# Merging the dilated groups tile by tile, turning the merged tiles a block sooner, and moving VectorE's lower weight parts behind a block

## What was changed

Three things are moved; no instruction is added or dropped. The arithmetic of the merge stays at its step, but its four tiles (three scalings and two additions each, on VectorE) are put behind one block each, at the four late steps from MERGE_AT + 1 on: two in the aq slot, two in the gate slot. The merged tiles are turned in blocks 3 to 6 of the gate slot and no longer in blocks 4 to 7; the tiles of the other branch keep theirs. VectorE's split of a unit, which stood right behind the half that frees its buffer, is put behind the first block of the half that follows, all through the second block; ScalarE's part of the split stays where it was.

```diff
--- before.py
+++ after.py
@@ -95,6 +95,8 @@
            "d2": (FAR, STEP_FROM["bv", 2] + 10, 2), "s": (PICKS, STEP_FROM["gate", 1, 0] + 12, 3)}
 DOTS_FROM = STEP_FROM["bk", 0] + 4
 MERGE_AT = BATCHES["d2"][1] + 2 * len(FAR) + 2
+
+MERGED = tuple(MERGE_AT + 1 + 2 * t for t in range(4))
 MEMORY_TURNS = tuple(BATCHES["m"][1] + 8 + 4 * t for t in range(4))
 
 
@@ -825,7 +827,10 @@
 
         def y_tile(name, half, j):
 
-            return name[1] if name[0] == "gate" and name[2] == 0 and name[1] != 2 and half == 1 else None
+            if name[0] != "gate" or name[2] or name[1] == 2:
+                return None, None
+            t = 4 * half + j - (3 if name[1] == 1 else 4)
+            return (name[1], t) if 0 <= t < TOK else (None, None)
 
         def y_columns(b, t):
             return slice(t, SEQ, TOK) if b == 1 else slice(t * P, t * P + P)
@@ -1281,8 +1286,8 @@
                         turn_tile(2 * LAYERS, 2 + j, 4)
                     if late and heads_turned(name, half, j)[0]:
                         turn_heads(*heads_turned(name, half, j))
-                    if late and y_tile(name, half, j) is not None:
-                        turn_y(y_tile(name, half, j), j)
+                    if late and y_tile(name, half, j)[0] is not None:
+                        turn_y(*y_tile(name, half, j))
                     if at_ in MEMORY_TURNS:
                         turn_y(2, MEMORY_TURNS.index(at_))
                     if 0 <= at_ - DOTS_FROM < 12 and (at_ - DOTS_FROM) % 2 == 0:
@@ -1830,8 +1835,8 @@
                     left_hi_tile(2 * LAYERS, 2 + j)
                 if late and heads_turned(name, half, j)[0]:
                     heads_of(*heads_turned(name, half, j))
-                if late and y_tile(name, half, j) is not None:
-                    y_hi_part(y_tile(name, half, j), j)
+                if late and y_tile(name, half, j)[0] is not None:
+                    y_hi_part(*y_tile(name, half, j))
                 if at_ in MEMORY_TURNS:
                     y_hi_part(2, MEMORY_TURNS.index(at_))
                 if 0 <= at_ - DOTS_FROM < 12:
@@ -2548,15 +2553,16 @@
                     note(v.tensor_tensor(ast2[:, 3, 32 * g:32 * g + 32], ast2[:, 4, 32 * g:32 * g + 32],
                                          ast2[:, 5, 32:64], ALU.mult))
                 settle()
-                for t in range(TOK):
-                    parts_ = [y[:, t, :] for y in (O0r, O[1], O[2])]
-                    for g in range(3):
-                        og_ = parts_[g].rearrange("p (a d) -> p a d", d=DH2)
-                        share = ast2[:, 3, 32 * g + 8 * t:32 * g + 8 * t + 8].unsqueeze(2).to_broadcast([P, 8, DH2])
-                        note(v.tensor_tensor(og_, og_, share, ALU.mult))
-                    settle()
-                    link(v.tensor_tensor(parts_[1], parts_[1], parts_[0], ALU.add))
-                    v.tensor_tensor(parts_[1], parts_[1], parts_[2], ALU.add).then_inc(y_done, 1)
+
+            def merge_tile(t):
+                parts_ = [y[:, t, :] for y in (O0r, O[1], O[2])]
+                for g in range(3):
+                    og_ = parts_[g].rearrange("p (a d) -> p a d", d=DH2)
+                    share = ast2[:, 3, 32 * g + 8 * t:32 * g + 8 * t + 8].unsqueeze(2).to_broadcast([P, 8, DH2])
+                    note(v.tensor_tensor(og_, og_, share, ALU.mult))
+                settle()
+                link(v.tensor_tensor(parts_[1], parts_[1], parts_[0], ALU.add))
+                v.tensor_tensor(parts_[1], parts_[1], parts_[2], ALU.add).then_inc(y_done, 1)
 
             def biased_gate(name, j):
                 b, use = place["slot", name, j]
@@ -2610,8 +2616,8 @@
                 at_ = STEP_FROM[name] + 2 * (4 * half + j) + late
                 if late and name == ("ak",) and half == 0 and j < 2:
                     left_lo_tile(2 * LAYERS, 2 + j)
-                if late and y_tile(name, half, j) is not None:
-                    y_lo_part(y_tile(name, half, j), j)
+                if late and y_tile(name, half, j)[0] is not None:
+                    y_lo_part(*y_tile(name, half, j))
                 if at_ in MEMORY_TURNS:
                     y_lo_part(2, MEMORY_TURNS.index(at_))
                     if at_ == MEMORY_TURNS[-1]:
@@ -2626,6 +2632,8 @@
                         maxima2(kind, n)
                 if at_ == MERGE_AT:
                     merge_groups()
+                if at_ in MERGED:
+                    merge_tile(MERGED.index(at_))
                 for _ in range(ROUNDS.get(name, (0,) * 8)[4 * half + j] if late else 0):
                     select(c.tick("round") - 1)
                 if late and name == ("gate", 0, 1) and half == 1:
@@ -2671,6 +2679,8 @@
 
             dve.wait_ge(s_rope2, 16)
             dve.wait_ge(s_mask, 16 * 2)
+
+            due_split = 0
             for name in SLOTS2:
                 last_use = place["slot", name, 3][1]
                 if halves_of(name) == 2:
@@ -2683,17 +2693,21 @@
                             second(name, half, j, 1)
                         if half == halves_of(name) - 1:
                             take_second(name, j)
+                        if j == 0:
+                            split_to(due_split)
                         if half and name == ("wout", 1):
                             if j:
                                 norm_tile(2 * LAYERS + 1, j - 1)
                             if j >= 2:
                                 left_lo_tile(2 * LAYERS + 1, j - 2)
                     if half < halves_of(name) - 1:
-                        split_to(c.unit + 2)
+                        due_split = c.unit + 2
                         if name == ("wout", 1):
+                            split_to(due_split)
                             split_expert(0, 0)
                             split_expert(0, 1)
-                split_to(c.unit + 3)
+                due_split = c.unit + 3
+            split_to(due_split)
             norm_tile(2 * LAYERS + 1, 3)
 
             def routed(t):
```

## The program it belongs to

```python
def second_block(x, mem, ...):
    n = rmsnorm_2(h, g_mix[l])
    aq, ak, av, iq, ik, iw, bq, bk, bv, mq = split_cols(n @ w_in[l], IN_SPLITS)
    ...
    y_a = dsa_attention(aq, ak, av, iq, ik, iw)        # each query picks its 128 keys
    y_b = dilated_attention(bq, bk, bv)                # three groups of 8 heads
    y_m = memory_attention(mq, rmsnorm_2(mem, g_mem[l]), w_mem_kv[l])
    gates = jax.nn.sigmoid(n @ w_gate[l] + b_gate[l])
    merged = (gates[:, :, 0] * (y_a @ w_branch[l, 0])
              + gates[:, :, 1] * (y_b @ w_branch[l, 1])
              + gates[:, :, 2] * (y_m @ w_branch[l, 2]))
    h = h + merged @ w_out[l]
    h = h + hier_moe(rmsnorm_2(h, g_ffn[l]), ...)
    return rmsnorm_2(h, g_final)

def dilated_attention(q, k, v):        # per block of 128 queries
    for gi, (window, dil) in enumerate(((128, 1), (512, 4), (2048, 16))):
        ...
        lse = jax.nn.logsumexp(logits, axis=-1)
        outs.append(softmax(logits) @ v)
        lses.append(lse)
    alpha = jax.nn.softmax(jnp.stack(lses, axis=2), axis=2)
    o = jnp.einsum('bqgh,bqghd->bqhd', alpha, jnp.stack(outs, axis=2))
```

## The kernel as it stood

| | |
|---|---|
| median of 3 runs | 2643.08 us (2642.53 to 2645.61) |
| the profiled execution | 2641.67 us, span 2639.8 us |
| mean granted TensorE clock | 0.979 |
| TensorE (PE) busy | 2516.6 us, 95% |
| VectorE (DVE) busy | 1481.7 us, 56% |
| ScalarE (ACT) busy | 1082.2 us, 41% |
| GpSimd (POOL) busy | 105.0 us, 4% |
| chain that ended last | PE 85%, DVE 6%, ACT 5%, DMA 2%, issue 2% |

### Profiler output for the unedited kernel

One profiled execution on the slowest core, in us unless ns is written; L12 is line 12 of the kernel. 1 busy time (PEld: TensorE's weight loads), 2 busy tenths in 40 slices (PEclk: granted clock), 3 DMA queues, 4 the chain that ended last, 5 costly groups with the idle time before them and its releaser, 6 DMA issues.

```text
span 2639.8 us, 32422 instructions
## 1 busy us (share of the span) xinstructions
PE 2516.6 (95%) x12034; PEld 2078.6 (79%) x12034; DVE 1481.7 (56%) x2365; ACT 1082.2 (41%) x1762; POOL 105.0 (4%) x135
## 2 busy tenths in 40 slices
PE   7999999999999999999999999999988999799995
PEld 5878877888878778888888878778867788578884
DVE  5545644444455545663444462667864445689895
ACT  5454423222234554442222233343334423377773
POOL 1000001000000000000000000010000001001111
PEclk9999999999999999999999998999999999899997
DMA  5221363332222122243222222212202324399995
GB/s 175 84 70 62 119 202 97 99 98 96 95 80 96 64 72 84 96 144 119 98 96 95 95 69 69 92 61 84 80 33 73 114 84 131 128 363 394 400 392 189
DMA packets 154504, 336.26 MB, mean 127 GB/s; under 512 B 12579, under 2 KB 59811, under 8 KB 153761
## 3 DMA queue, kind: packets, MB, share of 16 engines
q1 hardware_dynamic: 142496, 287.62, 31.5%
q0 software_dynamic: 9600, 38.85, 4.6%
q10 hardware_dynamic: 2304, 8.39, 0.8%
HBM read 319.03 MB, written 23.10 MB: 130 GB/s over the span
## 4 chain that ended last, share of the span: by engine, by line
PE 85%; DVE 6%; ACT 5%; DMA 2%; issue 2%; SPq 0%; ACTq 0%; DVEq 0%; POOLq 0%
PE bank L849 25%; PE bank L851 25%; PE bank L850 25%; PE bank L1223 2%; ACT whi L1463 2%; PE bank L1008 1%; PE bank L1032 1%; DVE wlo L1986 1%; DMA raw<-in_w_out 1%; PE bank L1191 1%; PE bank L1206 1%; ACT p L1761 1%; PE bank L871 1%; DMA x<-in_x 1%; PE bank L932 1%
## 5 line engine op out<-in xcount | busy, mean ns | idle before, releaser
L1986 DVE TENSOR_TENSOR wlo<-raw,whi 128x2048 fp32r<-128x2048 f32 (+2 forms) x177 | 399.4, 2259 | 532.0 <-ACT whi L1463 531.5
L849 PE MATMUL bank<-whi,nThi 128*128 128x512 f32 (+1 forms) x1408 | 580.2, 412 | 16.8 <-DVE wlo L1986 8.1
L1463 ACT ACTIVATE whi<-raw 128x2048 fp32r<-128x2048 f32 (+2 forms) x177 | 333.5, 1887 | 603.7 <-PE bank L851 579.5
L851 PE MATMUL bank<-whi,nTlo 128*128 128x512 f32 (+1 forms) x1408 | 552.7, 393 | 0.0
L850 PE MATMUL bank<-wlo,nThi 128*128 128x512 f32 (+1 forms) x1408 | 550.8, 391 | 0.0
L849 PE MATMUL bank<-nThi,whi 128*128 128x512 f32 x864 | 341.4, 395 | 0.7 <-DVE nTlo L2014 0.7
L849 PEld LDWEIGHTS bank<-whi,nThi 128*128 128x128 f32 x1408 | 276.8, 197 | 77.7 <-issue 12.9
L850 PE MATMUL bank<-nTlo,whi 128*128 128x512 f32 x864 | 337.8, 391 | 0.0
L851 PE MATMUL bank<-nThi,wlo 128*128 128x512 f32 x864 | 337.7, 391 | 0.0
L851 PEld LDWEIGHTS bank<-whi,nTlo 128*128 128x128 f32 x1408 | 276.3, 196 | 55.6
L850 PEld LDWEIGHTS bank<-wlo,nThi 128*128 128x128 f32 x1408 | 277.7, 197 | 45.9
(11 more groups left out here) (432 smaller groups left out, 3639.0 us busy)
## 6 DMA issues: line engine op xcount, KB each, us to landing
raw<-in_w_in SPq DMA_DIRECT2D x144, 512.0 KB, 4.6
rawx<-in_w SPq DMA_DIRECT2D x96, 512.0 KB, 7.3
raw<-in_w SPq DMA_DIRECT2D x96, 512.0 KB, 6.6
raw<-in_w_ffn_in SPq DMA_DIRECT2D x88, 512.0 KB, 4.6
raw<-in_w_ffn_out SPq DMA_DIRECT2D x44, 512.0 KB, 4.0
raw<-in_w_out SPq DMA_DIRECT2D x24, 512.0 KB, 4.7
raw<-in_w_gate SPq DMA_DIRECT2D x24, 512.0 KB, 4.4
y_rows<-ysb ACTq DMA_DIRECT2D x16, 512.0 KB, 8.2
```

What stands on the lines that cost most here:

```text
L849: nc.tensor.matmul(o, lh, rh, start=first, stop=False)
L851: return nc.tensor.matmul(o, ll, rh, start=False, stop=last)
L1463: return nc.scalar.activation(whi[:, s, 0:width], raw[:, s, 0:width], ACT.Copy)
L1986: return v.tensor_tensor(wlo[:, s, 0:width], raw[:, s, 0:width], whi[:, s, 0:width].bitcast(F32), ALU.subtract)
```

## On the chip

New time over old: 0.9916, so faster.

The changed kernel takes 2621.80 us (median of 4 runs, 2619.54 to 2625.31) against 2644.35 us of the kernel before (4 runs, 2642.53 to 2646.28). The ratio is 0.9916, with a 95% interval of 0.9904 to 0.9929: 22 us faster, where 13 were forecast. Ahead of everything that was moved the changed kernel's trace is already behind: the same matmul, the first behind the wait for x at the end of the first block, starts at 1535.6 us before and at 1540.0 us after. From there to the end the changed kernel is 20.7 us shorter. Of these 4.4 us, 2.7 arise between the same two matmuls of the first block (44.1 us from 363.5 us on before, 46.8 us from 364.8 us on after), at a mean granted clock of 1.00 before and 0.94 after.

A forecast was written before the change was run, and what follows sets the result against it. TensorE was taken to set the second block's pace. Merge 5 us, turns 4 and split 5 make 14, less 1 for new waits: 2643 - 13 = 2630 us, 8 times in 10 between 2623 and 2637.

The forecast's parts named there:

- 5 us for the split: Second block, VectorE's put-off split: 4 us from TensorE's stops for copies of O and 1 us from its softmax waits.
- the softmax waits: TensorE's waits for softmax weights in the second block, 7.9 us: 1 us gained, ScalarE's own part stays.
- The copies' part: Four stops of TensorE, 6.8 us, while VectorE splits before copying O: 4 us gained.
- the 1 us that the sum took off for new waits: Deduction of 1 us from the summed gain of 14 us, for waits that come up behind.
- Clock behind the small stops: Slow matmuls were counted behind the merge's stop, some 1.2 us, and behind the wait ahead of the branch slot.
- The merge: Gate slot: merging one tile per block frees the bank before TensorE asks, ending a 7.8 us wait; net 5 us gained.
- a stop for bank 5: At the last aq tile, the first merged tile waits in bank 5 for busy VectorE: new stop of about 3.5 us.
- The sooner turns: Ahead of the branch slot: turns end a block (2.75 us) earlier, against a 3.2 us wait and slow matmuls: 4 us.
- A block's delay of the split: Second block: the split is needed two units, some 22 us, later, so delaying it a block is free.
- The gain passed on to the end: TensorE is on the path up to the end of the stage, so the gain passes on.
- The feared slowdown: Shared bank 5 and splits in softmax-filled blocks cost more than they free: about 2649 us; chance of slower 0.03.

## Afterwards

### Why the gain was foreseen and its size was not

The forecast was 2630 us, 13 us faster; measured were 2621.8 us, 22 faster. The direction was right; the measured time lies 1.2 us below the forecast range of 2623 to 2637.

**The main cause of the outcome is the put-off split of VectorE.** With it alone the kernel took 2630.1 us, 13.5 us under the kernel before; with the merge and the turns alone 2636.4 us, 7.2 us under it. The prediction had them the other way round: 5 us for the split and 9 for the merge and the turns. Where the 13.5 us lie shows in the trace of the kernel with the put-off split alone: from the first turn of a key tile (ak) to the last value product of the dilated groups TensorE needs 341.3 us instead of 353.2. Of these 11.9 us, 8.2 are stops that are gone (14.1 less 5.9, single stops added up), and two drops of the clock that are gone explain another 3.1.

**The step that failed: the softmax waits.** TensorE stops seven times, 7.9 us in all, for p, the softmax weights that it is to turn. The prediction put most of that down to ScalarE's own half of the split, which is not moved, and counted 1 us of it as gain; 7.7 us were gained. The trace before shows whose the stops were. At a half's start, in the kernel before (start us, duration us, instruction, idle before and releaser; lines of the three engines by time):

```profile
1722.36 1.90 ACT L1463 ACTIVATE whi<-raw 128x2048 fp32r<-128x2048 f32 x1
1723.12 1.16 PE L1191 MATMUL bank<-bk,bq 64*128 64x128 f32 x16
1724.37 2.29 DVE L1986 TENSOR_TENSOR wlo<-raw,whi 128x2048 fp32r<-128x2048 f32 x1 [3.33 <-ACT whi L1463]
1726.58 0.28 DVE L2418 CUSTOM_DVE_ANT_0 p<-bank,masks 128x128 f32<-128x128 f32 x1
...
1727.74 0.40 ACT L1761 ACTIVATE p<-p,ast 128x128 f32<-128x128 f32 x1 [3.48 <-DVE ast L2425]
...
1729.53 0.63 PE L1206 MATMUL bank<-ident,p 128*128 128x128 f32 x4 [2.30 <-ACT p L1761]
```

The logits of the first step are ready at 1724.3 us (1723.12 + 1.16). VectorE waits for whi, splits until 1726.6 and only then takes the maxima; ScalarE, done with whi at 1724.3, waits 3.48 us for them before its exponentials, and TensorE waits for p. The row names ScalarE as the one that TensorE waited for, but ScalarE had itself been waiting for VectorE. The same place in the changed kernel's trace:

```profile
1723.96 1.90 ACT L1468 ACTIVATE whi<-raw 128x2048 fp32r<-128x2048 f32 x1
1724.72 1.16 PE L1196 MATMUL bank<-bk,bq 64*128 64x128 f32 x16
1726.02 0.29 DVE L2423 CUSTOM_DVE_ANT_0 p<-bank,masks 128x128 f32<-128x128 f32 x1 [4.36 <-PE bank L1196]
...
1727.19 0.40 ACT L1766 ACTIVATE p<-p,ast 128x128 f32<-128x128 f32 x1 [1.33 <-DVE ast L2430]
...
1728.99 0.63 PE L1211 MATMUL bank<-ident,p 128*128 128x128 f32 x4 [0.16 <-ACT p L1766]
1729.08 2.29 DVE L1991 TENSOR_TENSOR wlo<-raw,whi 128x2048 fp32r<-128x2048 f32 x1
```

The maxima start 0.14 us after the logits are ready (1724.72 + 1.16) instead of 2.30 us, and TensorE's stop is 0.16 us instead of 2.30. Over the whole second block the stops for p fell from 7.9 to 0.2 us. That the place of the first step was the harm, and not the work of the split, is shown by a kernel with the old merge and turns in which the split stood only half a block later, behind the first small step of the half and ahead of the second: 2628.4 us, also with 0.2 us of waits for p.

**The copies' part: 4 us forecast, 3.0 measured.** TensorE stops four times, 6.8 us in all, until VectorE has copied O, the value products, out of a bank. The prediction took all four for stops behind a split. Three are; the fourth, 1.04 us, has the rotation of another tile ahead of its copy and stands in every kernel. The three are gone, but two new ones of 1.33 and 1.40 us have come, at copies that now have the put-off split just ahead of them, so 3.8 us are left. The put-off split also brings 1.4 us more of stops for the relu of the index scores, in place of the 1 us that the sum took off for new waits.

**Clock behind the small stops: left out.** The prediction counted slow matmuls behind the merge's stop and behind the one ahead of the branch slot, not behind the stops of 2 us. Granted clock (the value after the busy times) of the stretch behind two of them, and of one that kept its clock, in the kernel before:

```profile
1730.10:1734.20 4.10, 4.10 (x15) 2.85 (x15) 0.95 (x5) 2.40 (x10) 0.00 (x0) 0.58 0.21 80
1834.20:1837.40 3.20, 3.20 (x16) 2.71 (x17) 0.58 (x1) 1.87 (x9) 0.00 (x0) 1.00 0.48 182
1927.90:1934.90 7.00, 7.00 (x41) 5.96 (x42) 2.58 (x19) 2.20 (x10) 0.00 (x0) 0.76 0.44 150
```

and the same work in the changed kernel, with its one drop ahead of the merge as the last line:

```profile
1729.60:1732.10 2.50, 2.50 (x15) 1.87 (x15) 2.46 (x6) 1.26 (x6) 0.00 (x0) 1.00 0.00 0
...
1924.10:1929.60 5.50, 5.47 (x41) 4.64 (x42) 4.32 (x20) 2.22 (x10) 0.00 (x0) 1.00 0.47 145
...
1853.40:1860.40 7.00, 7.00 (x41) 5.82 (x42) 5.89 (x27) 3.34 (x16) 0.00 (x0) 0.76 0.46 153
```

The first and third stretch took 4.1 and 7.0 us at a mean granted clock of 0.58 and 0.76, and 2.5 and 5.5 us at 1.00: 1.6 and 1.5 us on top of the stop itself. Slow matmuls start 0.43 us apart, fast ones 0.23. The Trainium skill, "TensorE: Matmul & The Clock Gate", section "Wait — 56ns, not 53.3ns?", has 426.7 ns at 1.2 GHz and 215.7 ns at 2.4 GHz for 512 columns; the trace agrees on the slow figure and lies at about 227 ns on the fast one (23 steps from 1959.61 to 1964.83 us before). From the first ak turn to the last value product the changed kernel is 10.3 us shorter (353.2 to 343.0), of which the stops in this stretch explain 8.2 and the clock most of the rest (two drops gone, one come). The stops alone do not settle how many drops an execution has: the kernel with the merge and the turns alone has the same stops in this stretch as the kernel before, and three drops instead of two. So the clock's 3.1 us are those of single profiled executions; how much of the 13.5 us they make over all runs is not shown.

**The merge: the mechanism and the new stop were right.** VectorE merged four tiles, 3.3 us each, before it freed the bank that the gate slot wanted. With one tile per block the 7.8 us stop became 0.3 us, and a stop for bank 5 came up as forecast, 2.9 us against about 3.5 foreseen. What the sum had as net 5 us left out that stop's own price in clock: seven slow matmuls behind it, at 0.20 us more each, 1.4 us. Added to the put-off split, with the turns at their old blocks, the merge by tiles brought 7.5 us (2630.1 to 2622.6).

**The sooner turns: 4 us forecast, nothing measured.** The merged tiles were turned a block sooner, so that the branch slot need not wait for the last of them. The wait ahead of the branch slot did fall from 3.2 to 0.7 us. But the bank 5 stop, booked against the merge, belongs to the turns: with the turns put back to their old blocks it was gone, the 3.2 us wait was back, and the kernel took 2622.6 us against 2621.8. In the traces, the stretch of merge and gate slot is even 2.4 us shorter with the turns put back (40.4 against 42.8 us), and the one behind it 1.3 us longer. The stop also stood, at 2.9 us, in the kernel whose split was at its old place. So the 7 us of merge and turns come from the merge by tiles, where the prediction had 5 us for the merge and 4 for the turns.

**The rest held.** A block's delay of the split was free on the weight side: no wait of TensorE for wlo shows in the second block of the changed kernel. The gain passed on to the end: from the first matmul of the experts to the end of the span the two kernels need 335.5 and 336.2 us. The feared slowdown, to 2649 us by the shared bank 5 and by splits in busy blocks, had the bank 5 stop right, and it was outweighed.

### What to carry to other kernels

An engine that works in program order should not stand in front of a wait, however short the work behind it, while small pieces are due that another engine needs at once: here, moving a 2.3 us instruction by half a block, in every half of the second block, was worth 15.2 us, twice the 7.5 us of breaking up a 13 us piece of work. When a row says that TensorE waited for ScalarE, look what ScalarE was waiting for before it is called the cause; and where results share a bank with something else, moving one of them sooner trades one wait for another.

### What the runs showed of the hardware

Stops of TensorE of the same length had different sequels. In the kernel before, those of 2.30 and 2.33 us were followed by a granted clock of 0.58 and 0.76 over the next stretch, that of 2.24 us by 1.00; in the changed kernel a stop of only 1.40 us, at 1853 us, was followed by 0.76 and cost 1.5 us more. At the same place, behind the same stop of 1.41 us, the kernel with the put-off split alone kept its clock (the stretch behind it; the granted clock stands behind the five busy times):

```profile
1850.40:1856.40 6.00, 6.00 (x46) 5.20 (x47) 5.39 (x26) 2.78 (x12) 0.00 (x0) 1.00 0.54 179
```

The kernel with the merge and the turns alone stops at the same places as the kernel before, up to the merge, and for the same lengths within 0.05 us. Behind its stop of 2.30 us, where the kernel before fell to 0.58, it kept its clock, and behind its stop of 2.24 us, where the kernel before kept it, it did not:

```profile
1733.60:1737.60 4.00, 4.00 (x28) 3.19 (x29) 0.95 (x5) 2.87 (x13) 0.00 (x0) 1.00 0.37 143
1836.60:1843.60 7.00, 7.00 (x42) 5.87 (x44) 0.97 (x2) 2.42 (x10) 0.00 (x0) 0.76 0.22 83
```

So a short stop costs either its own length or some 1.5 us more, and neither its length nor its place tells which. The clock also fell with no stop just ahead: in all six traces it stood near 0.50 for some 15 us around 1595 us. In the kernel before it fell at 1583.7 us, 24 us behind the last stop (0.19 us), while TensorE ran products of 68 columns back to back.
